# Four pairs of gate products of a merge made ahead of it, in the two stages before

## The diff under test

The eight gate tiles (two gates, four token blocks) of column block 0 are made ahead of the merge. The first three come after the second loop's last products, the other five in ten halves of four matmuls in steps 1 to 10 of the second result. Their sigmoids are kept in eight F32 tiles on the space of the loops' rings. The merge then takes the items of column blocks 0 and 1 by turns, and those of block 0 without gate matmuls. The first load of `wg` changes place with one conversion of MLP weights. Three gate slots now stand ahead of the wait for the loop's last eviction.

```diff
+EARLY_BANK = [4, 2, 3, 5, 6, 4, 5, 6]
+MERGE = [0, 4, 1, 5, 2, 6, 3, 7] + list(range(8, 32))
...
+        sge = ring(156, 8, [128, 512], F32)
...
             gate_root(4)
-            pl.wait_ge(lp_b, 52)
-            convert_ff1(11, 12)
+            pl.wait_ge(lp_b, 50)
+            load_wg(0)
             gate_root(5)
             pl.wait_ge(lp_b, 58)
-            load_wg(0)
-            convert_ff1(12, 13)
+            convert_ff1(11, 13)
...
+            def early_gate(e, part):
+                tg, ab, b = e // 2, e % 2, EARLY_BANK[e]
+                if part == 0:
+                    if e == 0:
+                        pe.wait_ge(wg_ld[0], 32)
+                    elif e == 3:
+                        pe.wait_ge(a_gv, NT)
+                    elif e == 5:
+                        pe.wait_ge(g_sa, 1)
+                    elif e == 6:
+                        pe.wait_ge(g_sb, 2)
+                    elif e == 7:
+                        pe.wait_ge(g_sa, 3)
+                for k in range(4 * part, 4 * part + 4):
+                    m = pe.matmul(psb(b), wg[0][:, k, ab, :], xnT[:, k, tg * 512:(tg + 1) * 512], start=(k == 0),
+                                  stop=(k == 7))
+                if part == 1:
+                    m.then_inc((g_pa, g_pb)[ab], 1)
+
             def second_result():
+                for t in range(60, 63):
+                    gate_slot(t)
                 pe.wait_ge(lp_eb, 16)
-                for t in range(60, 64):
-                    gate_slot(t)
+                early_gate(0, 0)
+                early_gate(0, 1)
+                gate_slot(63)
+                for e in (1, 2):
+                    early_gate(e, 0)
+                    early_gate(e, 1)
                 for n2 in range(18):
                     if n2 < 16:
                         inverse_step_two(16 + n2)
                     gate_slot(64 + n2)
+                    if 1 <= n2 < 11:
+                        early_gate(3 + (n2 - 1) // 2, (n2 - 1) % 2)
+                    if n2 == 2:
+                        pe.wait_ge(g_sb, 1)
+                    elif n2 == 6:
+                        pe.wait_ge(g_sa, 2)
...
-                for it in range(32):
+                for p, it in enumerate(MERGE):
                     j, tg = it // 4, it % 4
-                    b0, t0 = 4 * (it % 2), tg * 512
-                    wait_past(pe, g_m2, it - 1)
+                    b0, t0 = 4 * (p % 2), tg * 512
+                    if p == 1:
+                        pe.wait_ge(g_sa, 4)
+                        pe.wait_ge(g_sb, 4)
+                    wait_past(pe, g_m2, p - 1)
...
                     m.then_inc(g_yb, 1)
+                    if it < 4:
+                        continue
                     if tg == 0:
                         pe.wait_ge(wg_ld[j % 2], 32 * (j // 2 + 1))
...
+            def early_gate(e):
+                p, s = ((g_pa, g_sa), (g_pb, g_sb))[e % 2]
+                ac.wait_ge(p, e // 2 + 1)
+                act(sge[e], psb(EARLY_BANK[e]), AF.Sigmoid).then_inc(s, 1)
...
+                for e in range(3):
+                    early_gate(e)
                 for n2 in range(20):
                     gate_slot(64 + n2)
+                    if 3 <= n2 < 12 and n2 % 2 == 1:
+                        early_gate(3 + (n2 - 3) // 2)
...
+                for p, it in enumerate(MERGE):
+                    j, tg, b0, bb = it // 4, it % 4, 4 * (p % 2), p % 2
+                    ga, gb = (sge[2 * it], sge[2 * it + 1]) if it < 4 else (sga[it % 2], sgb[it % 2])
```

More of the change, by code:

```diff
@@ L1170, in merge @@
             def merge():
-                for it in range(32):
-                    b0, bb = 4 * (it % 2), it % 2
+                for it in range(4, 32):
+                    b0, bb = 4 * (MERGE.index(it) % 2), it % 2
+                    had = MERGE.index(it - 2) + 1 if it >= 6 else 0
                     ac.wait_ge(g_pa, it + 1)
-                    wait_past(ac, g_m1, it - 1)
+                    wait_past(ac, g_m1, had)
                     act(sga[bb], psb(b0 + 2), AF.Sigmoid).then_inc(g_sa, 1)
                     ac.wait_ge(g_pb, it + 1)
-                    wait_past(ac, g_m2, it - 1)
+                    wait_past(ac, g_m2, had)
                     act(sgb[bb], psb(b0 + 3), AF.Sigmoid).then_inc(g_sb, 1)
@@ L1559, in merge @@
             def merge():
-                for it in range(32):
-                    j, tg, b0, bb = it // 4, it % 4, 4 * (it % 2), it % 2
-                    ve.wait_ge(g_ya, it + 1)
+                for p, it in enumerate(MERGE):
+                    j, tg, b0, bb = it // 4, it % 4, 4 * (p % 2), p % 2
+                    ga, gb = (sge[2 * it], sge[2 * it + 1]) if it < 4 else (sga[it % 2], sgb[it % 2])
+                    ve.wait_ge(g_ya, p + 1)
                     ve.wait_ge(g_sa, it + 1)
-                    wait_past(ve, g_m, it - 1)
-                    tt(m1[bb], psb(b0), sga[bb], ALU.mult).then_inc(g_m1, 1)
-                    ve.wait_ge(g_yb, it + 1)
+                    wait_past(ve, g_m, p - 1)
+                    tt(m1[bb], psb(b0), ga, ALU.mult).then_inc(g_m1, 1)
+                    ve.wait_ge(g_yb, p + 1)
                     ve.wait_ge(g_sb, it + 1)
-                    tt(m2[bb], psb(b0 + 1), sgb[bb], ALU.mult).then_inc(g_m2, 1)
-                    ve.wait_ge(g_m1, it + 1)
-                    ve.wait_ge(g_m2, it + 1)
+                    tt(m2[bb], psb(b0 + 1), gb, ALU.mult).then_inc(g_m2, 1)
+                    ve.wait_ge(g_m1, p + 1)
+                    ve.wait_ge(g_m2, p + 1)
                     tt(mergedT[:, j, tg * 512:(tg + 1) * 512], m1[bb], m2[bb], ALU.add).then_inc(g_m, 1)
```

## What the kernel has to compute

```python
xn = rmsnorm(h, g_pre_mix[i])
p = jnp.einsum('bld,dc->blc', xn, w_in[i])
p_a, p_b, p_g = p[..., :split_a], p[..., split_a:split_b], p[..., split_b:]
y_a = spatial_gating(jax.nn.gelu(p_a), a_v_gain[i], a_w_s[i], a_b_s[i])
y_a = jnp.einsum('blc,cd->bld', y_a, w_out_a[i])
y_b = hyena_mixer(p_b, ...)            # two long convolutions, each as a Fourier transform in two steps
y_b = jnp.einsum('blc,cd->bld', y_b, w_out_b[i])
g_a, g_b = jnp.split(jax.nn.sigmoid(p_g), N_BRANCHES, axis=-1)
m = jnp.einsum('bld,de->ble', g_a * y_a + g_b * y_b, w_o[i])
h = h + rmsnorm(m, g_post_mix[i])
...                                    # then the MLP, w_ff1 and w_ff2
```

## Where the time went without the edit

| what | us |
|---|---|
| time, median of 3 runs (lowest, highest) | 1217.57 (1215.51, 1218.53) |
| the profiled execution: its time | 1221.21 |
| its span, slowest of 8 cores (core 6) | 1219.5 |
| spans of the 8 cores | 1196.7 to 1219.5 |
| second result, its first L778 matmul on core 6 | 501.38 |
| merge, its first matmul on core 6 | 528.18 |
| loads of `wg` for column block 1 issued, core 6 | 520.06 |
| load of `w_o` issued, core 6 | 521.84 |
| loads of `wg` for column block 2 issued, core 6 | 549.92 |
| the same on core 0 | 547.88 |
| TensorE busy over the span | 88% |

### Profiler output for the unedited kernel

How to read it: one execution, slowest core, us unless ns; L and a number is a source line. 1 busy time by engine, 2 the same in 40 slices (tenths; PEclk the granted TensorE clock), 3 DMA queues, 4 the chain that set the end, 5 groups by cost and what they waited for, 6 DMA issues and landing times.

```text
span 1219.5 us, 16881 instructions; the slowest of 8 cores (1196.7 to 1219.5 us)
## 1 busy us (share of the span) xinstructions
PE 1075.1 (88%) x5318; PEld 484.5 (40%) x5318; DVE 504.2 (41%) x669; ACT 586.1 (48%) x865; POOL 148.0 (12%) x135
## 2 busy tenths in 40 slices
PE   2588997888876778788999999999999999999997
PEld 0233443433332333343444444444444444444443
DVE  5798543548743577733334476510200110010011
ACT  3987744767744455331222268771165046206600
POOL 3499710000000001012001000000000000000000
PEclk9899998989998899999999999999999999999999
DMA  9359716659666677599968265661153234224301
GB/s 255 120 107 208 128 39 147 164 115 229 132 181 174 173 182 141 151 210 130 137 80 99 40 242 208 220 215 66 69 191 121 69 111 166 88 86 155 105 18 52
DMA packets 110712, 168.36 MB, mean 138 GB/s; under 512 B 23098, under 2 KB 72734, under 8 KB 109348
## 3 DMA queue, kind: packets, MB, share of 16 engines
q1 hardware_dynamic: 62276, 132.43, 33.0%
q0 software_dynamic: 48352, 34.87, 22.2%
HBM read 158.10 MB, written 54.53 MB: 174 GB/s over the span
## 4 chain that ended last, share of the span: by engine, by line
PE 65%; DVE 9%; issue 9%; ACT 8%; DMA 7%; POOL 2%; DVEq 0%; SPq 0%; ACTq 0%; POOLq 0%
PE ps L935 18%; PE ps L920 17%; PE ps L883 4%; PE ps L887 4%; DVE arena L1247 4%; PE ps L663 4%; PE ps L898 3%; DVE arena L1244 2%; DMA arena<-w_in 2%; PE ps L873 2%; PE ps L877 2%; DMA arena<-bd 2%; ACT arena L964 2%; ACT arena L1099 2%; POOL arena L501 2%
## 5 line engine op out<-in xcount | busy, mean ns | idle before, releaser
L920 PE MATMUL ps<-arena 128*128 128x512 bf16 x1024 | 225.4, 379 | 3.1 <-ACT arena L1197 1.9
L935 PE MATMUL ps<-arena 128*128 128x512 bf16 x1024 | 221.7, 379 | 0.0
L964 ACT ACTIVATE arena<-ps 128x512 bf16<-128x512 f32 (+2 forms) x208 | 131.1, 631 | 148.7 <-PE ps L883 95.1
L1244 DVE TENSOR_TENSOR arena<-ps,arena 128x1024 bf16<-128x1024 f32 (+2 forms) x144 | 133.4, 927 | 160.8 <-ACT arena L964 107.8
L1256 DVE RECIPROCAL stats<-stats 128x1 f32<-128x1 f32 (+1 forms) x50 | 8.1, 162 | 389.6 <-ACT stats L964 389.6
L935 PEld LDWEIGHTS ps<-arena 128*128 128x128 bf16 x1024 | 100.2, 98 | 120.8
L920 PEld LDWEIGHTS ps<-arena 128*128 128x128 bf16 x1024 | 99.4, 98 | 122.0 <-issue 4.9
L967 ACT ACTIVATE tabj<-ps 128x1024 bf16<-128x1024 f32 x32 | 32.8, 1025 | 210.8 <-PE ps L935 198.3
L964 ACT ACTIVATE ps<-ps 128x512 f32<-128x512 f32 x128 | 74.7, 583 | 47.2 <-PE ps L920 46.8
L501 POOL TENSOR_TENSOR arena<-arena 128x512 f32<-128x512 f32 x64 | 88.1, 1377 | 30.8 <-ACT arena L964 23.7
L1244 DVE TENSOR_TENSOR arena<-arena 128x512 bf16<-128x512 f32 (+4 forms) x89 | 80.9, 909 | 12.4 <-DVE arena L1247 5.5
(11 more groups left out here) (151 smaller groups left out, 1281.3 us busy)
## 6 DMA issues: line engine op xcount, KB each, us to landing
arena<-wff_bf_scratch SPq DMA_DIRECT2D x64, 512.0 KB, 3.4
arena<-x SPq DMA_DIRECT2D x32, 512.0 KB, 12.3
dk<-arena SPq DMA_DIRECT2D x32, 256.0 KB, 4.1
wff_bf_scratch<-w_ff POOLq DMA_DIRECT2D x16, 512.0 KB, 9.0
dz<-arena SPq DMA_DIRECT2D x32, 256.0 KB, 2.5
arena<-dk SPq DMA_DIRECT2D x32, 256.0 KB, 5.4
arena<-dz SPq DMA_DIRECT2D x32, 256.0 KB, 5.0
bd<-arena SPq DMA_DIRECT2D x32, 256.0 KB, 3.8
```

What stands on the lines that cost most here:

```text
L920: m = pe.matmul(psb(ff1_bank(tb, f)), w1b[n % 3][:, k, (f % 2) * 128:(f % 2) * 128 + 128], hnT[:, k, tb * 512:(tb + 1) * 512], start=(k == ...
L935: m = pe.matmul(psb(2 * s + half), fT[:, f, q * 128:(q + 1) * 128], wff2[:, f, half * 512:(half + 1) * 512], start=(f == 0), stop=(f == 31))
L964: return ac.activation(out=o, in_=in_, func=func, bias=bias, scale=scale)
L1244: return ve.tensor_tensor(out=o, in0=a, in1=b, op=op)
```

## Expected

Bounds: the second result's steps run on latencies; the merge is TensorE at full rate until its third column block waits for gate weights. Sum: -8.8 us, about 10 of wait, 2 of clock: near +3 us, 1220.5 us, range 1207 to 1227.

## Measured

The edit cost 1.0% of the run time.

The changed kernel took 1230.49 us (median of 4 runs), the kernel before 1216.69 us beside it: 13.8 us slower. The ratio is 1.010, 95% interval 1.006 to 1.014. The profiled execution spans 1228.5 us on its slowest core, against 1219.5 us before.

What follows compares the result with a forecast made beforehand.

Steps and rivals of the forecast that it cites:

- slower as the likeliest of the three outcomes: Whole kernel against the kernel before: slower 0.40, faster 0.33, the same 0.27.
- Removed from the merge: In the merge: 64 gate matmuls, eight groups of 1.73 us, taken out, 13.8 us.
- The first three tiles ahead of the first step of the second result: Before the result's first step: 5.2 us of tiles, about 1.7 us given back by three gate slots, costing some 3.5 us.
- The other five tiles woven into the steps: In the second result's steps: 8.7 us into 10.0 us of idle time, in pieces that don't fit, costing 1.5 us.
- The wait for the third column block's weights: In the merge: weights needed after some 29 us, queued behind transfers landing 42 us after its start; TensorE waits 8 to 15 us.
- the sum: Whole kernel: -8.8 us, plus about 10 of wait, plus 2 of clock, near +3 us, 1220.5 us.
- The clock's term: In the merge behind the wait: TensorE comes back at half clock for some matmuls, 2 us more.
- The order of the queue as the explanation: GpSimd's weight queue: delivering in order, block 2's weights stand behind w_o and a conversion, so TensorE waits 8 to 15 us.
- The strongest way to the other side: Weight queue delivers earlier issued weights in time: nearly all 8.8 us stays, core 6's 5 us wait goes, 1206 us.
- The slowest core: Core 6: had 5 us of this wait already, queue-bound in both kernels, shifts by what the result's steps grow.

Runs made afterwards that it cites:

- the six kernels with the full volume: Kernel before (1216.69 us), changed kernel (1230.49), changed with block 2's weights ahead (1228.29), block 3's too (1231.07), 35 woven matmuls out (1219.68); kernel before, block 2's earlier (1215.53).

## Afterwards

### Why the prediction was wrong

It forecast 1220.5 us in a range of 1207 to 1227 us, with slower as the likeliest of the three outcomes; the kernel took 1230.5 us. Its direction and the mechanism of the wait hold; what the gate matmuls cost in the steps of the second result and the length of the wait for gate weights were too small.

**Main cause.** The merge's gate weights come through GpSimd's DMA queue, which in this stretch is full with `w_o` and the MLP's weights (114.7% of 16 engines from 560 to 584 us, where all other transfers had 0.1%). With the changed kernel's early gates TensorE wants them sooner than the queue can bring them. TensorE waits 7.5 to 17.1 us for the weights of column block 2 on all eight cores (5.0 us on one core before), and the 13.8 us of matmuls taken out of the merge are gone: on the slowest core it lasts 173.8 us against 173.0 us. With block 2's weights at the head of the queue, and the two last parts of the MLP's second weights and some conversions moved behind the gates' weights (the relieved queue), the changed kernel waited for them nowhere over 0.3 us. Its merge took 152.2 to 154.1 us and the whole kernel 1210.5 us, 0.34% faster than the kernel before (interval 0.16 to 0.52%). The relieved queue in the kernel before gave nothing (1214.6 against 1215.7 us).

**Removed from the merge: eight gate tiles of 1.73 us, 13.8 us.** Right: with the relieved queue the merge took 154.1 us in the changed kernel and 168.7 us in the kernel before, 14.6 us less, each on its slowest core.

**The first three tiles ahead of the first step of the second result: 3.5 us.** Somewhat high. From the loop's last eviction to the first step it is 8.4 us after and 5.2 to 6.2 us before, on the cores whose records are complete: 2.2 to 3.2 us.

**The other five tiles woven into the steps: 1.5 us.** This is the step that failed first. They cost 5.5 us: the second result's steps took 23.8 to 26.8 us on the eight cores before and 29.3 to 32.3 us after. The 10 us of idle time in that stretch was taken for room. Idle time fell by only 1 us, from 9.6 to 8.7 us on the slowest cores, since most of it is waiting for another engine's result: TensorE's waits for VectorE's products of the spatial gating even grew, from 3.1 to 4.6 us:

```profile
PE ps L809 <- DVE arena L1244: 3.1, 3, 1.3
PE ps L813 <- DVE arena L1294: 4.6, 3, 2.4
```

(The first line is from the kernel before, the second from the changed one.) That TensorE's added work delays what VectorE waits for, and so its products, is the likely reason, and no run tried it by itself. With 35 of the 40 woven matmuls left out, and their sigmoids and waits kept, the steps took 24.3 to 26.9 us again and the kernel 1219.7 us. So the merge starts 8 us later and not 5 us.

**The wait for the third column block's weights: 8 to 15 us, about 10 in the sum.** The mechanism was right: an issue 16 us earlier (at 534 and not 550 us) bought nothing, since the transfers ahead in the queue took what they had taken before (the conversion 47.1 and not 46.4 us). The size was low: 7.5 to 17.1 us on the eight cores, and 17.1 us on the slowest. There the forecast had the weights land with the conversion, 42 us after the merge's start, and TensorE want them after 29 us. The conversion landed after 44 us, as it was issued 2.9 and not 4.7 us ahead of the merge, the weights 4 us behind it, for which the sum had nothing, and TensorE wanted them after 31 us. The clock's term, 2 us, measured 3.0 us: sixteen matmuls took 6.5 us and not 3.5 us, at a granted clock of 0.55, that is 1.2 GHz for most of them, after 17.1 us in which TensorE did nothing.

The Trainium skill, page "DMA: Bandwidth & Descriptors", section "Two DMAs through the same engine are not ordered", says that within one queue of one DMA engine descriptors start in order but are pipelined, and that nothing orders transfers across the 16 engines. The trace agrees as far as it shows this: the first half of block 2's gate weights was issued right behind the conversion (534.2 and 533.5 us) and landed 4.6 us ahead of it (575.9 and 580.5 us), the second half 4 us behind it.

**The order of the queue as the explanation.** The prediction told the loss by what stands ahead of block 2's weights, and that is half of it. With those weights at the head of the queue the kernel still took 1228.3 us, and with block 3's put ahead as well 1231.1 us; in the latter all of the wait was at block 4, 5.0 to 17.2 us. What holds is the queue's volume. In the six kernels with the full volume, block 4's weights landed 78 to 96 us after the load of block 1's gate weights was issued, in whatever order. Without waits the changed kernel wants them after 76 to 77 us; the kernel before wants them after 91 to 93 us, at the edge of what the queue does.

**The strongest way to the other side: earlier issued weights land in time, 1206 us.** It did not happen in the changed kernel. With the relieved queue, where it does, the kernel took 1210.5 us; the 4 us between are what the woven tiles cost beyond the forecast (5.5 and not 1.5 us).

**The slowest core.** It was argued that the slowest core of the kernel before, having waited already, would shift only by the growth of the steps. Comparing slowest cores, the merge's start moved by 8.2 us and its length by 0.8 us, which is that. But the medians of the runs differ by 13.8 us and the spans of the profiled executions by 9.0 us, and the 5.0 us wait of the profile before was worth little in its median: with block 2's weights landing earlier the kernel before took 1215.5 us, ratio 1.0006. The other seven cores had not waited for gate weights at all, now all wait 7.5 us or more, and the forecast priced only the one. Its sum was not of one piece either: it added the whole wait and the clock's term to the kernel before, although the slowest core had 5.0 us of that wait and the slow matmuls behind it already.

What stays open: why the queue is as slow as it is. It carried 2.96 MB in 24 us and filled all engines with it; the size of its packets, the casts and the copies between DRAM regions were not tried one by one. The run that relieved the queue changed its order and its volume together; that order alone does not help is shown, that volume alone would is not. The traces allow an estimate: in the kernel before with the relieved queue block 2's weights stood behind `w_o` alone and landed 36 to 39 us after the load of block 1's was issued, and the changed kernel wanted them after 35 to 38 us, so that putting them ahead of `w_o` as well would be worth some 4 us at most.

### What to carry to other kernels

Work moved off a busy engine also moves every later need for data earlier: before moving it, take from the trace how long the DMA queue needs from its first transfer of the stage to each one that the stage waits for, and compare it with the engine's time to the same point without waits. If the queue has no slack (in the kernel before 84 to 95 us of queue against 91 to 93 us of TensorE), the gain can be lost whatever the order of the transfers, until some of the volume is moved behind the need. Idle time inside a chain of short dependent steps isn't room: here 8.7 us of matmuls put into a stretch with 9.6 us of idle time cost 5.5 us.

### What the runs showed that was not expected

Reordering transfers moved the wait and kept its size: 17.1 us at the merge's ninth item, and with the gate weights of blocks 2 and 3 put ahead 17.2 us at its seventeenth, in kernels of 1230.5 and 1231.1 us. And a pair of 256 KB loads of gate weights took 5.7 us to land (median of the two) where the queue was empty and up to 49.5 us where it was full, with the engines' share at 114.7% by GpSimd's queue alone.
